# Seven eighths of the output projection moved into the last pair of a hybrid decoder step (RWKV-7 and gated linear attention, 8 cores)

## The chip, the cores and the metric

The kernel runs on the 8 cores of one Trainium2 chip, each core on its own. The metric is the device time of the slowest core in microseconds (us). Every core computes one eighth of the prompt's tokens at the output (128 tokens, "own" tokens) and one of the 8 samples, but runs the recurrences over the whole prefix that its tokens need.

## The reference

One layer, one step, width 1024, in float32:

```python
xn = rmsnorm(h)
proj = xn @ w_in                     # r, k, v, decays, rates, GLA q, k, v, gates
a = rwkv7(...)                       # 16 heads of 64, state [64 x 64] per head
b = gla(...)                         # 4 heads of 128 x 256
merged = sigmoid(gate_a) * a + sigmoid(gate_b) * b
h = h + merged @ w_o                 # the output projection, 1024 x 1024
g, u = split(rmsnorm(h) @ ffn_w_gu)  # 1024 x 5632
h = h + (silu(g) * u) @ ffn_w_down   # 2816 x 1024
y = rmsnorm(h)
```

The output projection sums over the 1024 channels of `merged`. A channel block of 128 is one pair of RWKV heads.

## The kernel before, in words

All data stands with channels on the partitions and tokens along the free axis. KT = 8 channel tiles, NP = 8 pairs of heads, NO = 129 own columns (128 prompt tokens and the sample). A matmul in float32 is two records of PE in the trace, each with a weight load (PEld), so it is four instructions.

The order is: norm, low-rank inputs, the GLA heads (`gla_head`), then the eight RWKV pairs, then the output projection, a mean square, the FFN, and a last norm. All matmuls except transposes go through the helper `mm` (L579), so that line holds nearly everything of PE.

For a pair i the work of PE has two parts. `chunk_products(i)` makes what belongs to the chunks of 64 tokens: the Gram matrices, transposes, the gate projection ("G", 8 matmuls of `own`), the head sums of the pair before ("mean", "var"), the Gram matrices of the own tokens (`own_grams`), the "bonus" sum, and the inverse of the triangular matrices by levels, which starts when `x_dense` is signalled, followed by the maps of the chunks (`AFTER`). Between these stand projections of the next pair, `keys(...)`, which are empty for the last pair. The triangular inverse has a detour: VectorE masks the Gram matrices, SP writes them to a DRAM buffer and reads the diagonal blocks back (`relay`, L447 and L450), VectorE inverts the 16x16 blocks (`block_inverses`, L1602 to L1618), SP writes them out (L453) and reads them back (L460), VectorE spreads them (L1676, `x_dense`), and the levels can begin. In the last pair POOL spreads the other factor at the same time (L554).

Then the chunk chain of pair i runs: 16 steps (`chunk_step`, from the loop over SLOTS = 32 slots, one step in each even slot). A step is two matmuls of 64x64 by 64 columns, and VectorE's update of the state (L1562) goes back into the next step. Between the steps stand the wide projections of pair i + 1 (`projection`), which the chain of the last pair doesn't have. The last two steps also make the pair's output. `head_sums` "mean" and "var" in bank 1, with `centre`, `norm_square`, `norm_root` and `merge`, turn it into the merged channels `MG[:, i, :]`, signalled by `merged`.

After the last merge, `unit(u, MG)` for u = 0..7 makes the projection: 8 matmuls for each of 8 output tiles, in banks 0 to 3 in turn (NB = 4). VectorE adds the residual (L1743, from HX, loaded by POOL's queue after the last merge), ScalarE squares, and `mean_square(0)` sums in bank 4. ScalarE takes the logarithm and exponential, VectorE scales (L1747), and the FFN's 44 units begin.

SP's queue loads all weights in order, each load waiting for its slot. For pair i it loads L, K, V, R, then runs the relay of pair i - 1, then loads G. After the last relay it loads eight `w_o` tiles and the first eight of 44 `w_gu` tiles, 512 KB each, into 16 slots `UR` (L489), which lie where the inputs `x_parts` were; later tiles wait for `unit_done`.

The queues do what the program's order says; there is no planner for the stretch of the last pair.

## Time and profile before

| what | us |
|---|---|
| median of 3 runs | 1102.77 |
| lowest and highest of them | 1099.33 and 1129.05 |
| the profiled execution | 1102.76 |
| its span, slowest core (core 3) | 1101.0 |
| spans of the other cores | 1085.6 to 1097.1 |
| mean granted clock of the cores | 0.926 to 0.941 |

The profile shows one execution. The time of an execution is 1.8 us more than the span of its slowest core, which runs from its first to its last instruction. PE is TensorE, PEld its weight loads, DVE VectorE, ACT ScalarE, POOL GpSimd, SP SyncE. A granted clock of 1.00 is 2.4 GHz, 0.50 is 1.2 GHz. What stands in square brackets at the end of a line of the timeline is the idle time of the engine just before it and what released it; "issue" means nothing that the profile shows.

### The profile page before, as it was taken

How to read it: one execution, taken by the hardware profiler on the slowest of the kernel's cores; microseconds unless marked ns; L12 is line 12 of the kernel's file. 1: busy time of each engine (PE TensorE's matmuls, PEld its weight loads, DVE VectorE, ACT ScalarE, POOL GpSimd, SP SyncE). 2: the span in 40 equal slices, each digit the busy share in tenths (PEclk: the TensorE clock that was granted, in tenths of full speed). 3: DMA queues.
4: the chain of work that ended last, by engine and by line, in shares of the span. 5: the costliest groups of instructions: out<-in, count | busy, mean ns of one | idle time of the engine just before them, and what ended most of it. 6: DMA issues, size and time to landing. Idle time of an engine off the chain costs nothing.

```text
span 1101.0 us, 27237 instructions; the slowest of 8 cores (1085.6 to 1101.0 us)
## 1 busy us (share of the span) xinstructions
PE 1000.1 (91%) x12400; PEld 888.7 (81%) x12400; DVE 471.9 (43%) x1043; ACT 321.6 (29%) x552; POOL 147.3 (13%) x86
## 2 busy tenths in 40 slices
PE   6799999998898999899899999999999947789997
PEld 3789989898798698598688688688787846689996
DVE  0933333433263564555554555565555542210001
ACT  4452423332541441441431441332323300110010
POOL 0300000001131211211311211320320210000000
PEclk9799999999899899899899799899899975699999
DMA  8310303111211111120121130130320163379641
GB/s 261 114 59 25 106 24 106 46 66 56 57 28 41 61 37 31 60 43 26 61 42 25 61 63 5 62 64 2 81 45 2 27 196 131 103 244 332 251 166 66
DMA packets 73620, 90.23 MB, mean 82 GB/s; under 512 B 54160, under 2 KB 56416, under 8 KB 71328
## 3 DMA queue, kind: packets, MB, share of 16 engines
q1 hardware_dynamic: 72416, 85.84, 25.9%
q0 software_dynamic: 1088, 2.64, 0.8%
q8 instruction: 98, 1.61, 0.6%
q14 instruction: 18, 0.15, 0.0%
HBM read 80.06 MB, written 8.40 MB: 80 GB/s over the span
## 4 chain that ended last, share of the span: by engine, by line
PE 80%; DVE 8%; issue 5%; ACT 3%; DMA 3%; SPq 1%; DVEq 0%; ACTq 0%
PE bank L579 78%; ACT phase L1069 1%; DMA phase<-in_w_glo 1%; PE bank L876 1%; DVE phase L1551 1%; DMA gram_relay<-phase 1%; DVE phase L1546 1%; DVE phase L1562 1%; DVE phase L1421 1%; DMA phase<-gram_relay 1%; ACT L1065 1%; PE bank L852 1%; SPq L410 1%; DVE phase L1712 1%; PE bank L840 0%
## 5 line engine op out<-in xcount | busy, mean ns | idle before, releaser
L579 PEld LDWEIGHTS bank<-phase 64*64 64x64 f32 (+2 forms) x4504 | 180.1, 144 | 89.6 <-issue 41.5
L579 PE MATMUL bank<-phase 64*64 64x64 f32 (+3 forms) x4504 | 223.5, 237 | 27.8 <-DVE phase L1562 17.1
L579 PE MATMUL bank<-phase,kept 64*64 64x64 f32 (+2 forms) x2368 | 212.0, 265 | 10.9 <-ACT phase L1069 7.9
L579 PEld LDWEIGHTS bank<-phase,kept 64*64 64x64 f32 (+1 forms) x2368 | 182.0, 168 | 26.4 <-issue 7.3
L579 PE MATMUL bank<-x_parts,wk_high 128*128 128x342 f32 x624 | 154.7, 331 | 14.6 <-DVE x_parts L1405 10.2
L579 PE MATMUL bank<-kept 128*128 128x129 f32 (+3 forms) x752 | 135.0, 319 | 17.7 <-ACT phase L1069 8.4
L579 PEld LDWEIGHTS bank<-kept 128*128 128x128 f32 (+1 forms) x752 | 101.8, 200 | 32.4 <-DVE kept L1672 8.2
L579 PEld LDWEIGHTS bank<-x_parts,wk_high 128*128 128x128 f32 x624 | 106.6, 191 | 19.4 <-issue 10.7
L1069 ACT ACTIVATE phase<-bank,kept 128x342 f32<-128x342 f32 (+2 forms) x120 | 62.0, 536 | 186.7 <-PE bank L579 182.3
L579 PE MATMUL bank<-kept,phase 64*64 64x64 f32 (+2 forms) x2072 | 93.8, 231 | 20.0 <-issue 19.5
L579 PE MATMUL bank<-x_parts,wv_high 128*128 128x342 f32 x384 | 106.5, 362 | 0.0
L579 PEld LDWEIGHTS bank<-kept,phase 64*64 64x64 f32 (+2 forms) x2072 | 86.3, 146 | 24.1 <-issue 22.4
L579 PE MATMUL bank<-wv_high,x_parts 128*128 128x256 f32 (+1 forms) x544 | 100.3, 284 | 1.6 <-ACT phase L1149 1.6
L579 PE MATMUL bank<-x_parts,wk_low 128*128 128x342 f32 x312 | 100.5, 322 | 0.0
L1069 ACT ACTIVATE phase<-phase 128x1025 f32<-128x1025 f32 (+4 forms) x93 | 76.8, 836 | 80.0 <-DVE phase L1756 37.7
L1069 ACT ACTIVATE phase<-bank 128x512 f32<-128x512 f32 (+1 forms) x102 | 45.3, 478 | 144.3 <-PE bank L579 94.4
L579 PEld LDWEIGHTS bank<-wv_high,x_parts 128*128 128x128 f32 (+1 forms) x544 | 80.9, 182 | 3.5 <-ACT phase L1149 2.0
L579 PE MATMUL bank<-wv_low,x_parts 128*128 128x256 f32 (+1 forms) x288 | 79.2, 280 | 0.0
L579 PEld LDWEIGHTS bank<-x_parts,wv_high 128*128 128x128 f32 x384 | 67.9, 203 | 5.7 <-issue 0.5
L1562 DVE SCALAR_TENSOR_TENSOR phase<-bank,phase 128x64 f32<-128x64 f32 x128 | 36.0, 282 | 78.0 <-PE bank L579 76.7
L579 PE MATMUL bank<-x_parts,wv_low 128*128 128x342 f32 x192 | 64.4, 335 | 0.0
L579 PEld LDWEIGHTS bank<-x_parts,wk_low 128*128 128x128 f32 x312 | 59.5, 191 | 0.0
(150 smaller groups left out, 959.6 us busy)
## 6 DMA issues: line engine op xcount, KB each, us to landing
kept<-in_w_gu SPq DMA_DIRECT2D x44, 512.0 KB, 18.7
kept<-in_w_pair SPq DMA_DIRECT2D x32, 512.0 KB, 4.8
kept<-in_w_d SPq DMA_DIRECT2D x8, 1408.0 KB, 9.4
kept<-in_w_gla SPq DMA_DIRECT2D x8, 1024.0 KB, 6.9
phase<-in_xT SPq DMA_DIRECT2D x8, 513.0 KB, 8.6
kept<-in_w_gla SPq DMA_DIRECT2D x8, 512.0 KB, 6.4
gram_relay<-phase SPq DMA_DIRECT2D x16, 256.0 KB, 3.9
kept<-in_w_o SPq DMA_DIRECT2D x8, 512.0 KB, 9.1
```

The costliest lines, as they stand in the source:

```text
L410: sp.dma_start(GPAR, glapar[:, :]).then_inc(par_loaded, 16)
L579: return nc.tensor.matmul(out, lhsT, rhs, start=start, stop=stop)
L852: last = nc.tensor.transpose(bank[QUERIES_BANK[hf]][:, c * CR:(c + 2) * CR], AR0[:, cc:cc + 2, :].rearrange("p c t -> p (c t)"), IDF)
L876: last = nc.tensor.transpose(bank[TOKENS_BANK[m]][:, c * P:(c + 1) * P], src[:, (4 * (m % 2) + c) * P:(4 * (m % 2) + c + 1) * P], IDF)
L1065: nc.scalar.add_instruction(mybir.InstLoadActFuncSet(name=nc.get_next_instruction_name(), act_func_set_id=which, ins=[], outs=[]))
L1069: return nc.scalar.activation(out, in_, func, bias=bias, scale=scale)
L1421: ins = V_.scalar_tensor_tensor(dst[:, c0:c0 + m], bank[b][:, 0:m], rest, t0[:, c0:c0 + m], ALU.mult, ALU.add)
L1546: V_.scalar_tensor_tensor(K, K, par1(P_KK), EM, ALU.mult, ALU.mult).then_inc(kk_ready, 1)
L1551: V_.tensor_tensor(AR0, K[:, 0:T].rearrange("p (c t) -> p c t", t=CR), EP[:, :, 0:CR], ALU.mult).then_inc(ar_ready, 1)
L1562: V_.scalar_tensor_tensor(SS[(c + 1) % 2], bank[3][:, 0:HD], DC[:, c:c + 1], NS[:, c, :], ALU.mult, ALU.add).then_inc(s_ready, 1)
L1712: last = V_.tensor_tensor(of_parity(NS, hf), src, each(decay, CR), ALU.mult)
```

## The change

The projection is a sum over pairs, so its part for pairs 0 to 6 can be made before the last pair is merged. The change issues these 7 x 8 = 56 of the 64 matmuls (`out_parts`) in the second part of the last pair: output tiles 0, 1, 2 over pairs 0 to 5 ahead of `own_grams` (18 matmuls), tiles 3, 4 over the same pairs behind it (12), tile 5 (6) and then tiles 0 to 5 for pair 6 (6) behind the "bonus" sum, and tiles 6, 7 over pairs 0 to 6 in the chunk chain, one matmul in each odd slot from 3 to 29 (14). They add up in three banks with up to three tiles of 129 columns each: bank 0 (tiles 0 to 2), bank 1 (3 to 5), bank 4 (6, 7). After the last merge eight matmuls remain, in three groups, each of which signals `out_done`.

For bank 1 to be free, the last pair's head sums go to bank 2 (`sums_bank`), and the mean square goes to bank 7. The `w_o` tiles get places of their own (`OT`): the pair's K, V, R and G weights, two of the split K weights and two of the slots of `UR`. SP loads tiles 0 to 4 after G of the last pair, as these places come free, and 5 to 7 and HX in the middle of the last relay, ahead of the wait for `blocks_ready`. The slots `UR` now hold `w_gu` tiles alone: 14 are loaded after the relay, the last two when the projection is done. HX lies where the own inputs XO were. Weight semaphores of the GLA part and of the pairs are shared (`weights_loaded`), so the waits on them count on by GH. Not shown below are the lines that only follow from this: the semaphores' names and counts, `sums_bank(i)` in place of 1 on ScalarE and VectorE, bank 7 in place of 4 for the mean square, and unit numbers without KT.

```diff
@@ -93,7 +93,11 @@
         if i:
             jobs += [(("mean", i - 1), (1,)), (("var", i - 1), (1,))]
         jobs += [(("G", i), ONE), (("bonus", i), ONE)]
-    return jobs + [(("mean", NP - 1), (1,)), (("var", NP - 1), (1,))]
+    return jobs + [(("mean", NP - 1), (2,)), (("var", NP - 1), (2,))]
+
+
+def sums_bank(i):
+    return 2 if i == NP - 1 else 1
 
 
 def numbered(jobs):
@@ -115,7 +119,10 @@
 LOW = {key: n + 1 for n, key in enumerate(SPLITS[2:])}
 
 NU, ND, NB = 16, 4, 4
-UNITS = KT + 2 * FT
+UNITS = 2 * FT
+OUT_GROUPS = ((0, (0, 1, 2)), (1, (3, 4, 5)), (4, (6, 7)))
+OUT_LOADED = (8, 9, 10)
+LOADED_AHEAD = [16] * KT + [16 * len(units) for b, units in OUT_GROUPS] + [0] * (NU - KT - 3)
 
 
 SLOTS = 2 * NC
@@ -315,7 +322,10 @@
         DR = [at(wb_at + F * j, F) for j in range(ND)]
         assert wb_at + ND * F <= par_at
         o = PHASE
-        H, HX, X2, SQ = [at(take(KT * NO), KT, NO) for _ in range(4)]
+        OT = [at(a, D) for a in (wb_at + W_K, wb_at + W_V, wb_at + W_R, ws_at, ws_at + D, wb_at + W_G,
+                                 xh_at + 14 * D, xh_at + 15 * D)]
+        HX = at(xo_at, KT, NO)
+        H, X2, SQ = [at(take(KT * NO), KT, NO) for _ in range(3)]
         HID = at(take(FT * NO), FT, NO)
         RS = at(take(NO), NO)
 
@@ -439,7 +451,11 @@
                     sp.wait_ge(g_clear, 1)
                     sp.dma_start(GA2[0:16, :], w_gla2[0, :, :]).then_inc(gw_loaded["A2"], 16)
 
-            def relay(i):
+            def out_tile(u):
+                sem_ = slot_loaded[OUT_LOADED[u // 3]]
+                sp.dma_start(OT[u], w_o[u, :, :]).then_inc(sem_, 16)
+
+            def relay(i, meanwhile=None):
 
                 sp.wait_ge(gram_ready, i * 2 + 2)
                 for e in range(2):
@@ -449,6 +465,8 @@
                 sp.wait_ge(relay_g, i * 32 + 32)
                 sp.dma_start(GB_, gram_dram[:].rearrange("(q x) -> q x", x=PITCH)[:, 0:16 * CR]
                              .rearrange("q (r t) -> q r t", t=CR)[:, :, 0:16]).then_inc(relay_b, 16)
+                if meanwhile:
+                    meanwhile()
                 sp.wait_ge(blocks_ready, i + 1)
                 sp.dma_start(inv_dram[:].rearrange("(q x) -> q x", x=512), XI.rearrange("p r x t -> p (r x t)")
                              ).then_inc(relay_x, 16)
@@ -479,15 +497,32 @@
                     relay(before)
                     sp.wait_ge(done[2], JOB[2, ("G", before)])
                 pair_part(i, "G", W_G, W_LORA)
-            relay(NP - 1)
-
-            sp.wait_ge(done[2], JOB[2, ("V", NP - 1)])
+
+            sp.wait_ge(pair_lo, 2 * NP - 1)
+            out_tile(0)
+            sp.wait_ge(pair_lo, 2 * NP)
+            out_tile(1)
+            sp.wait_ge(r_done, NP)
+            out_tile(2)
+            sp.wait_ge(done[2], JOB[2, ("K", NP - 1)])
+            out_tile(3)
+            out_tile(4)
+
+            def last_out_tiles():
+                sp.wait_ge(done[2], JOB[2, ("G", NP - 1)])
+                for u in (5, 6, 7):
+                    out_tile(u)
+                sp.dma_start(HX, xo.rearrange("k p n -> p k n")).then_inc(h_loaded, 16)
+
+            relay(NP - 1, last_out_tiles)
+
             for u in range(UNITS):
+                if u == NU - 2:
+                    sp.wait_ge(out_done, len(OUT_GROUPS))
                 if u >= NU:
                     sp.wait_ge(unit_done, u - NU + 1)
-                src = w_o[u, :, :] if u < KT else w_gu[(u - KT) // 2, :, (u - KT) % 2 * D:((u - KT) % 2 + 1) * D]
-                sp.dma_start(UR[u % NU], src).then_inc(u_loaded[u % NU], 16)
-                if u == NU + KT:
+                sp.dma_start(UR[u % NU], w_gu[u // 2, :, u % 2 * D:(u % 2 + 1) * D]).then_inc(u_loaded[u % NU], 16)
+                if u == NU:
                     for m in range(ND):
                         sp.dma_start(DR[m], w_d[m, :, :]).then_inc(d_loaded[m], 16)
             for m in range(ND, KT):
@@ -564,7 +599,6 @@
             pool.dma_start(wkvs[:, :, :], SW).then_inc(sw_stored, 16)
             pool.wait_ge(merged, NP)
             pool.wait_ge(s_stored, 16 * NP)
-            pool.dma_start(HX, xo.rearrange("k p n -> p k n")).then_inc(h_loaded, 16)
 
         def token_place(c, e):
 
@@ -814,6 +848,19 @@
                 pe.wait_ge(out_of[b], JOB[b, job] - 1)
                 mm(bank[b][:, 0:NO], BONES, src, True, True).then_inc(done[b], 1)
 
+            def out_parts(units, kts, stop=False):
+
+                for u in units:
+                    b, of_bank = OUT_GROUPS[u // 3]
+                    c = u % 3 * NO
+                    for kt in kts:
+                        last = mm(bank[b][:, c:c + NO], OT[u][:, kt * P:kt * P + P], MG[:, kt, :],
+                                  u % 3 == 0 and kt == 0, stop and u == of_bank[-1])
+                return last
+
+            def out_loaded(g):
+                pe.wait_ge(slot_loaded[OUT_LOADED[g]], LOADED_AHEAD[OUT_LOADED[g]])
+
             def chunk_products(i):
                 for m in range(3):
                     projection(i, SPREAD + m)
@@ -921,10 +968,22 @@
                     pe.wait_ge(var_sq, i)
                     head_sums(("var", i - 1), OS)
                 keys(range(KT))
+                if i == NP - 1:
+                    pe.wait_ge(merged, NP - 2)
+                    out_loaded(0)
+                    out_parts((0, 1, 2), range(NP - 2))
                 own_grams()
                 keys(range(KT, 2 * KT))
+                if i == NP - 1:
+                    pe.wait_ge(out_of[1], JOB[1, ("var", NP - 2)])
+                    out_loaded(1)
+                    out_parts((3, 4), range(NP - 2))
                 pe.wait_ge(rkr, i + 1)
                 head_sums(("bonus", i), RK, 2)
+                if i == NP - 1:
+                    out_parts((5,), range(NP - 2))
+                    pe.wait_ge(merged, NP - 1)
+                    out_parts(range(6), (NP - 2,))
                 keys(KEYS_FIRST)
                 keys(range(3 * KT, 4 * KT))
 
@@ -1006,28 +1065,29 @@
                     if s % 2 == 0:
                         chunk_step(i - 1, s // 2)
                     sample_step(i - 1, s)
+                    if i == NP and s % 2 and s >= 3:
+                        if s == 3:
+                            out_loaded(2)
+                        if s < 2 * 2 * (NP - 1) + 3:
+                            u, kt = 6 + (s - 3) // 2 // (NP - 1), (s - 3) // 2 % (NP - 1)
+                            out_parts((u,), (kt,))
                     for m in range(HEAD, SPREAD):
                         if i < NP and SLOT[m] == s:
                             projection(i, m)
                 if i < NP:
                     chunk_products(i)
             pe.wait_ge(o_ready, NP)
-            head_sums(("mean", NP - 1), O)
+            head_sums(("mean", NP - 1), O, 2)
             pe.wait_ge(var_sq, NP)
-            head_sums(("var", NP - 1), OS)
+            head_sums(("var", NP - 1), OS, 2)
 
 
             def taken(u):
 
-                if u < KT:
-                    pe.wait_ge(h_ready, u + 1)
-                elif (u - KT) % 2 == 0:
-                    pe.wait_ge(silu_ready, (u - KT) // 2 + 1)
-                else:
-                    pe.wait_ge(hid_ready, (u - KT) // 2 + 1)
+                pe.wait_ge(hid_ready if u % 2 else silu_ready, u // 2 + 1)
 
             def unit(u, x):
-                pe.wait_ge(u_loaded[u % NU], 16 * (u // NU + 1 + (u % NU < KT)))
+                pe.wait_ge(u_loaded[u % NU], 16 * (u // NU + 1) + LOADED_AHEAD[u % NU])
                 if u >= NB:
                     taken(u - NB)
                 for kt in range(KT):
@@ -1037,15 +1097,15 @@
             def mean_square(n):
                 for kt in range(KT):
                     pe.wait_ge(sq2, n * KT + kt + 1)
-                    last = mm(bank[4][:, 0:NO], ONES, SQ[:, kt, :], kt == 0, kt == KT - 1)
+                    last = mm(bank[7][:, 0:NO], ONES, SQ[:, kt, :], kt == 0, kt == KT - 1)
                 last.then_inc(ms_done, 1)
 
             pe.wait_ge(merged, NP)
-            for u in range(KT):
-                unit(u, MG)
+            for b, units in OUT_GROUPS:
+                out_parts(units, (NP - 1,), True).then_inc(out_done, 1)
             mean_square(0)
             pe.wait_ge(xn2_ready, KT)
-            for u in range(KT, UNITS):
+            for u in range(UNITS):
                 unit(u, X2)
             for m in range(KT):
                 pe.wait_ge(d_loaded[m % ND], 16 * (m // ND + 1))
@@ -1739,17 +1802,17 @@
             dve.wait_ge(h_loaded, 16)
 
             for m in range(KT):
-                dve.wait_ge(unit_done, m + 1)
-                V_.scalar_tensor_tensor(H[:, m, :], bank[m % NB][:, 0:NO], 0.5, HX[:, m, :], ALU.mult, ALU.add
+                dve.wait_ge(out_done, m // 3 + 1)
+                V_.scalar_tensor_tensor(H[:, m, :], bank[OUT_GROUPS[m // 3][0]][:, m % 3 * NO:(m % 3 + 1) * NO], 0.5, HX[:, m, :], ALU.mult, ALU.add
                                         ).then_inc(h_ready, 1)
             dve.wait_ge(ms_rs, 1)
             for kt in range(KT):
                 V_.scalar_tensor_tensor(X2[:, kt, :], H[:, kt, :], GAINS[:, 1, kt:kt + 1], RS, ALU.mult, ALU.mult
                                         ).then_inc(xn2_ready, 1)
             for ft in range(FT):
-                dve.wait_ge(unit_done, KT + 2 * ft + 2)
+                dve.wait_ge(unit_done, 2 * ft + 2)
                 dve.wait_ge(silu_ready, ft + 1)
-                V_.tensor_tensor(HID[:, ft, :], bank[(KT + 2 * ft + 1) % NB][:, 0:NO], HID[:, ft, :], ALU.mult
+                V_.tensor_tensor(HID[:, ft, :], bank[(2 * ft + 1) % NB][:, 0:NO], HID[:, ft, :], ALU.mult
                                  ).then_inc(hid_ready, 1)
             for m in range(KT):
                 dve.wait_ge(down_done, m + 1)
```

## Rows read from the trace of the kernel before

**Rows 1.** The page: clock by slice, instruction queue, chain, a weight load

```profile
PEclk9799999999899899899899799899899975699999
...
q8 instruction: 98, 1.61, 0.6%
...
PE 80%; DVE 8%; issue 5%; ACT 3%; DMA 3%; SPq 1%; DVEq 0%; ACTq 0%
...
L579 PEld LDWEIGHTS bank<-kept 128*128 128x128 f32 (+1 forms) x752 | 101.8, 200 | 32.4 <-DVE kept L1672 8.2
```

**Rows 2.** Windows of 20 us, PE: length, busy (records), clock, DMA share, GB/s

```profile
870.00:890.00 20.00, 11.91 (x208) 0.90 0.27 50
890.00:910.00 20.00, 12.58 (x314) 0.76 0.92 289
...
1000.00:1020.00 20.00, 20.00 (x182) 1.00 1.00 330
```

**Rows 3.** Timeline of PE: start, us, engine, line, operation, records

```profile
874.80 1.95 PE L579 MATMUL bank<-kept 128*128 128x129 f32 x16
...
887.51 0.77 PE L579 MATMUL bank<-kept 128*128 128x129 f32 x2 [6.35 <-ACT phase L1069]
893.75 3.68 PE L579 MATMUL bank<-kept,phase 64*64 64x64 f32 x64 [5.47 <-issue]
...
910.99 0.58 PE L579 MATMUL bank<-phase 64*64 64x64 f32 x6 [4.22 <-issue]
...
929.43 0.48 PE L579 MATMUL bank<-phase 64*64 64x64 f32 x4 [0.90 <-DVE phase L1562]
929.84 0.69 PE L579 MATMUL bank<-kept,phase 128*128 128x64 f32 x2
...
930.88 0.48 PE L579 MATMUL bank<-phase 64*64 64x64 f32 x4
...
938.82 0.48 PE L579 MATMUL bank<-phase 64*64 64x64 f32 x4 [0.39 <-DVE phase L1562]
...
944.58 0.80 PE L579 MATMUL bank<-kept 128*128 128x129 f32 x2 [1.18 <-DVE kept L1580]
...
949.49 16.80 PE L579 MATMUL bank<-kept 128*128 128x129 f32 x128 [2.51 <-DVE kept L1595]
...
971.11 11.06 PE L579 MATMUL bank<-phase,kept 128*128 128x129 f32 x82 [3.03 <-DVE phase L1747]
```

**Rows 4.** Windows of 2 us, PE: length, busy (records), clock, DMA share, GB/s

```profile
922.00:924.00 2.00, 2.00 (x43) 0.50 0.00 0
...
954.00:956.00 2.00, 2.00 (x19) 0.96 0.59 47
970.00:972.00 2.00, 0.89 (x4) 0.81 0.09 35
```

**Rows 5.** Timeline of DVE: the bonus product and x_dense

```profile
888.32 0.29 DVE L1674 TENSOR_TENSOR kept<-bank,phase 128x129 f32<-128x129 f32 x1 [1.00 <-PE bank L579]
892.42 1.23 DVE L1676 TENSOR_TENSOR kept<-phase,kept 128x1024 f32<-128x1024 f32 x1 [3.81 <-DMA phase<-inverse_relay]
```

**Rows 6.** Timeline of SP's queue: block inverses out, w_o tiles

```profile
885.11 0.33 SPq L453 DMA_DIRECT2D inverse_relay<-phase  x1
...
888.50 6.80 SPq L489 DMA_DIRECT2D kept<-in_w_o  x8
```

**Rows 7.** Timeline of DVE on core 0: two chain steps

```profile
921.66 0.28 DVE L1562 SCALAR_TENSOR_TENSOR phase<-bank,phase 128x64 f32<-128x64 f32 x1 [0.58 <-PE bank L579]
...
922.45 0.28 DVE L1562 SCALAR_TENSOR_TENSOR phase<-bank,phase 128x64 f32<-128x64 f32 x1 [0.34 <-PE bank L579]
```

**Rows 8.** Window of 2 us on core 0, PE

```profile
922.00:924.00 2.00, 1.09 (x12) 0.69 0.00 0
```

**Rows 9.** Timeline of ACT: output of the last pair, mean square's logarithm

```profile
943.44 0.33 ACT L1266 COPY kept<-bank 128x64 f32<-128x64 f32 x2 [26.12 <-PE bank L579]
...
968.11 0.37 ACT L1069 ACTIVATE phase<-bank,kept 128x129 f32<-128x129 f32 x1 [1.15 <-PE bank L579]
```

More of the change, by code:

```diff
@@ L351, in hybrid_step @@
         g_stored = sem("gla_stored")
-        pw = {part: sem(f"pair_weights_{part}_loaded") for part in "LKRVG"}
+        pw = weights_loaded
         p_start = sem("pair_buffers_free")
@@ L1089, in pair_high @@
                     job = JOB[2, (part, i - 1)]
-                    weight_high((part, i), WKH if part == "K" else WVH, src, D, pw[part], i * 16 + 16, done[2], job)
+                    weight_high((part, i), WKH if part == "K" else WVH, src, D, pw[part], (GH + i) * 16 + 16, done[2], job)
                 elif part == "K":
-                    weight_high((part, i), WKH, src, D, pw[part], 16, done[2], JOB[2, ("g K", GH - 1)])
+                    weight_high((part, i), WKH, src, D, pw[part], GH * 16 + 16, done[2], JOB[2, ("g K", GH - 1)])
                 else:
-                    weight_high((part, i), WVH, src, D, pw[part], 16, g_vps, GH * (NG + 1))
+                    weight_high((part, i), WVH, src, D, pw[part], GH * 16 + 16, g_vps, GH * (NG + 1))
             tables(LN_EXP)
@@ L1269, in norm_square @@
             def norm_square(i):
-                act.wait_ge(out_of[1], JOB[1, ("mean", i)])
+                b = sums_bank(i)
+                act.wait_ge(out_of[b], JOB[b, ("mean", i)])
                 f(OS, O, ACT.Square).then_inc(var_sq, 1)
             def norm_root(i):
-                act.wait_ge(done[1], JOB[1, ("var", i)])
-                f(OS, bank[1][:, 0:NO], ACT.Ln, EPS[1], 1.0 / HD).then_inc(out_of[1], 1)
-                act.wait_ge(out_of[1], JOB[1, ("var", i)])
+                b = sums_bank(i)
+                act.wait_ge(done[b], JOB[b, ("var", i)])
+                f(OS, bank[b][:, 0:NO], ACT.Ln, EPS[1], 1.0 / HD).then_inc(out_of[b], 1)
+                act.wait_ge(out_of[b], JOB[b, ("var", i)])
                 f(OS, OS, ACT.Exp, scale=-0.5).then_inc(dev_ready, 1)
@@ L1357, in _ @@
             for ft in range(FT):
[L1358 to L1359 removed]
+                act.wait_ge(unit_done, 2 * ft + 1)
+                f(HID[:, ft, :], bank[2 * ft % NB][:, 0:NO], ACT.Silu).then_inc(silu_ready, 1)
             tables(LN_EXP)
@@ L1584, in centre @@
                 dve.wait_ge(o_ready, i + 1)
-                dve.wait_ge(done[1], JOB[1, ("mean", i)])
-                V_.scalar_tensor_tensor(O, bank[1][:, 0:NO], -1.0 / HD, O, ALU.mult, ALU.add).then_inc(out_of[1], 1)
+                b = sums_bank(i)
+                dve.wait_ge(done[b], JOB[b, ("mean", i)])
+                V_.scalar_tensor_tensor(O, bank[b][:, 0:NO], -1.0 / HD, O, ALU.mult, ALU.add).then_inc(out_of[b], 1)
             def merge(i):
```

16 lines of the change are left out of this document (8 added, 8 removed).

## The prediction

> **What bounds the kernel now.** I read the page first. The chain that ended last is 80% PE, and the granted clock of the 40 slices is 8 to 10 tenths but for one place, slices 34 to 36, with 7, 5, 6 [rows 1]. So the kernel is bound by TensorE nearly everywhere, and the one stretch where it may not be is the last pair and what follows it. I work on core 3, the slowest, whose trace the page shows.
>
> The windows say how far PE is from full there: of 20 us it has 11.9 and 12.6 in 870 to 910, and all 20 at clock 1.00 in the FFN [rows 2]. The timeline of PE then gives the order of work of the last pair [rows 3]: the gate projection (it ends at 876.75), an idle 6.35 us until the "bonus" sum at 887.51, an idle 5.47 us until the inverse levels start at 893.75, a stall of 4.22 us ahead of 910.99 that nothing in the profile released, the chunk chain from 929 to 943.4, two head sums, and from 949.49 the whole output projection, dense: 128 records in 16.80 us, so 64 matmuls of two records each. Then the mean square, 3.03 us of idle, and the FFN.
>
> **What a moved matmul costs.** In the FFN 182 records take 20.00 us at clock 1.00 [rows 2]: 0.110 us a record, 0.22 us a matmul of 129 columns; at half clock twice that, 0.44. The 64 matmuls would be 14.1 us at full clock; they take 16.8 because the clock comes up only at about 954: 0.96 in 954 to 956 [rows 3, 4].
>
> **Part 1: 42 matmuls ahead of x_dense.** 18 go before own_grams, 12 before "bonus", 12 behind it: 42 x 0.22 = 9.2 us at full clock. The two idle stretches hold 6.35 + 5.47 = 11.8 us [rows 3]. From about 880.7 (the idle began at 881.2, behind some 0.5 us of own_grams) PE does 18 (4.0 us, to 884.7), own_grams (to 885.2), 12 (2.6, to 887.8), bonus, 12 (2.6, to 890.7). It then idles 3.0 us instead of 5.5, and x_dense still waits for the same load: VectorE starts it at 892.42, when the inverse blocks have landed [rows 5]. Is anything late for it? VectorE is busy with the block inverses until 885.1, when SP stores them [rows 6], and turns to own_grams' banks then: they are ready at 885.2 instead of 881.2. Behind them on VectorE stand the merge of pair 6 and the bonus product, done at 888.6 before, with 3.8 us to the landing of the load [rows 5]. So Part 1 costs 0. If the clock were at half in all of it, 42 x 0.44 = 18.5 us would not fit in 11.8: +6.7. I leave that out of the sum: PE comes there from dense work, and now stays dense to 890.7, and the clock's falls that I found have idle time ahead of them. A gain is possible: the 64 records at 893.75 take 3.68 us [rows 3]; at twice the clock they would take half, and some 3 us go over the first two rounds. But behind the 3.03 us of idle ahead of 971.11 the clock was 0.81 in the window and the FFN began slow [rows 3, 4], and 3.0 us of idle remain here. Bounds -3 and +6.7; I take 0.
>
> **Part 2: SP's queue and the loads.** Tiles 0 to 4 are issued while pair 6 ends, where earlier pairs loaded their next K, V and R; tiles 5 to 7 and HX (2.1 MB) after the gate job at 876.75, at about 0.85 us an issue (8 took 6.80), so to 880.3. Behind them in SP's queue stands the store of the inverse blocks, issued at 885.11 when VectorE has them [rows 6]: it is not held. At the 289 GB/s of the loaded stretch [rows 2] 2.1 MB take 7 us, to about 884 or 885: the relay's stretch of 885.11 to 892.42 just misses them, 2 us late if it doesn't. The fourteen w_gu tiles issued behind the relay press on it as the w_o tiles did. POOL's queue only loses the load of HX. Tile 5 is needed at 885.2, 8 us behind its issue. FFN's loads: 14 of its 16 slots are full long before, the other two wait for the projection, and are used 14 units (25 us) on. Bounds 0 and +2, I take 0.
>
> **Part 3: the unexplained stall.** The 4.22 us ahead of 910.99 come with DMA at 92% busy in 890 to 910 [rows 2, 3]; the page has a queue of kind "instruction" with 98 packets for 1.61 MB, 16 KB each [rows 1]. So I read it as PE waiting for its code behind the weight tiles. The change issues 14 tiles in place of 16 here and moves 42 matmuls x 4 instructions = 168 instructions in front, so the boundary falls elsewhere in the same loaded stretch. Bounds: -4.2 (gone) and +4.2 (one more such). I take 0.
> The Trainium skill ("Runtime: NRT & Kernel Launch", section "Instruction fetch mechanics") says that code is refilled in 16 KiB blocks of 256 instructions while the current one runs, and that this is mostly hidden. The block size agrees with the 16 KB of the page; that it is hidden does not agree with my reading of the 4.22 us [rows 3]. By that rule Part 3 would be 0 at both ends, and the rival (b) below would lose most of its chance.
>
> **Part 4: 14 matmuls in the chunk chain.** A chain step at half clock is 0.48 us of PE behind 0.39 us of idle [rows 3], 0.87 us in all. A filler starts 0.41 us after the step's own start (929.43 to 929.84), where 128x128 weights follow 64x64 ones; the fillers there (two matmuls, of 64 columns) make a step of 1.45 us (929.43 to 930.88), so about 0.5 each [rows 3]. With 129 columns: 0.41 + 0.44 + about 0.14 to change back = 0.99, against 0.87: +0.12 a step, 14 steps +1.7 us. At full clock the same parts give some 0.3 + 0.22 + 0.1 = 0.6 (an estimate from those at half clock), within the step's 0.79 (921.66 to 922.45 on core 0 [rows 7]), so it costs nothing, and the step itself is 0.08 shorter.
> Which clock? Core 0, whose chain begins at 920, had 0.69 in 922 to 924, so it came in at full clock [rows 8]; core 3 was at 0.50 before it [rows 4]. What stood ahead of each fall that I found is PE with idle time in it, and the fillers take up the idle time of the chain. I think it likelier than not that they keep or bring back the full clock on most cores: then -0.08 x 14 = -1.1, the last step and the pair's output (2.0 us to 943.44, where ScalarE starts [rows 9]) -0.7, and one head sum -0.4 (0.80 each [rows 3]). Sum of Part 4: -2.2 warm, +1.7 cold. Bound above, every filler whole and serial: 14 x 0.80 = +11.2.
>
> **Part 5: the tail.** Before: projection from 949.49, the logarithm of the mean square at 968.11 [rows 3, 9]: 18.6 us. After: 8 matmuls remain, in groups of 3, 3, 2, at half clock since the 6 us ahead of them are sparse (two head sums): groups done at 1.3, 2.6, 3.5 us. An operation of VectorE on 128x129 is 0.29 [rows 5], a square of ScalarE is taken for 0.3; HX is loaded ahead. The last H is done at 4.3, its square at 4.6. The mean square's 8 matmuls follow from 3.5: cold all through they end at 7.0; if the clock rises 4.6 us after the dense work began, as it did before (949.5 to 954), at about 5.8. I take 5.9 with the way to ScalarE: 18.6 - 5.9 = **-12.7**. Bounds: -11.5 (cold) and -15.3 (8 matmuls at full clock; the squares then end last, at 3.2). The pause of 3 us and the cold start of the FFN come as before; 44 units and 8 down tiles stay PE bound at 1.00.
>
> **Sum**, against the profiled execution (1102.76 us, span 1101.0; the median of the runs is 1102.77): 0 + 0 + 0 - 2.2 - 12.7 = -14.9: **1088 us**, -1.4%.
>
> **The rivals.**
> (a) The chain stays at half clock and the fillers lengthen it: +1.7 - 12.7 = -11.0: 1092. For it: 0.50 in 922 to 924 on core 3, where PE is busy 2.00 of 2 [rows 4]. Against it: other work is added just there.
> (b) The code stall goes away with the shifted boundary, or the clock holds over the shorter idle: another -3 to -5 on the forecast: 1084. For it: the idle at 888 to 894 halves. Against it: 3.0 us of idle were enough elsewhere.
> (c) Slower: the fillers are not hidden at all. Each adds its isolated 0.80 us [rows 3] and its two weight loads in front, 0.20 each by their mean [rows 1], on the path from one chunk to the next: 14 x 1.20 = +16.8; with the tail's -12.7 it is 1107. It decides from 0.91 us a filler on. Against it: the row with two fillers in a step of 1.45 us gives 0.3 each over 0.87.
> (d) The change doesn't do what it says: tiles and HX hold up the inverse blocks, and the PE gap is only moved: +2 to +7 of the 7 us that 2.1 MB take, on the forecast 1090 to 1095.
>
> **How the numbers follow.** Forecast 0.47, (a) 0.30, (b) 0.12, (c) 0.03, (d) 0.08. The forecast's own range is 1085 to 1091. The whole range leaves out (c), the far end of (b) and little of (d): 1081 to 1097. A measurement of this kernel tells about 2% from no change, 22 us: faster than 1080.7 needs (b) in full and a warm tail, 0.07; slower by over 2% is beyond even (c), 0.02; within 2% 0.91.
>
> **What would show it.** Right: 84 records of PE in the old idle stretches from 881 to 891; x_dense and the start of the levels where they were; chain steps at 0.79 or less at clock 1.00; 16 records of projection behind the last merge, and some 6 us from there to the logarithm. Wrong: chain steps of 1 us or more; a start of the levels later by over 1 us; a PE stall of over 5 us behind the weight tiles; FFN windows with PE under 20 of 20.

## The result, and the profile after

| | before | after |
|---|---|---|
| median of 20 runs, us | 1104.8 | 1097.42 |
| lowest, us | 1099.33 | 1091.92 |
| the profiled execution, us | 1102.76 | 1095.32 |
| its span, slowest core | 1101.0 (core 3) | 1093.5 (core 0) |

The ratio is 0.9919, with a 95% interval of 0.9901 to 0.9938: 0.8% faster, clearly more than nothing and well under the 1.4% of the forecast. On the forecast's base of 1102.77 us that is 1093.8 us: outside the forecast's own 1085 to 1091, inside the whole range of 1081 to 1097, and nearest to the 1092 of rival (a). The medians are over all 20 runs; the ratio leaves out the slow ones, in which the cores of a die run longer at a lower granted clock.

Two profiled executions of this kernel can't be compared by one core each, as the cores differ by 15 us among themselves. So the timelines of all eight cores were cut at the same seven events, and the pieces averaged. The events, on SP's and VectorE's timelines: the issue of the diagonal block load in the last relay, the issue of the inverse store, the start of VectorE's spreading of the inverses (x_dense), the first and the last state update of the last pair's chain, the end of the last merge, and the start of VectorE's scaling of the FFN's input.

| piece, mean of 8 cores, us | before | after | change |
|---|---|---|---|
| start to the diagonal block load of the last relay | 870.6 | 872.5 | +1.8 |
| to the store of the inverses | 9.95 | 10.5 | +0.6 |
| to x_dense | 7.1 | 7.2 | +0.1 |
| to the first state update of the chain | 32.9 | 30.8 | -2.0 |
| the chain, first to last state update | 13.4 | 17.3 | +3.9 |
| to the end of the last merge | 6.6 | 6.6 | 0 |
| the tail, to the scaling of the FFN's input | 19.2 | 6.7 | -12.4 |
| to the end | 132.4 | 131.6 | -0.9 |
| span | 1092.2 | 1083.2 | -9.0 |

The first row carries noise of several us (it runs from 863 to 877 us over the cores of one execution), the pieces behind it much less. The tail gave what was expected of it; the chunk chain took a third of it back.

The view of all cores of the changed kernel (span and mean granted clock):

```profile
core 0: 1093.5 us, clock 0.927
...
core 3: 1078.2 us, clock 0.937
...
core 6: 1075.3 us, clock 0.945
```

The timeline of PE on its slowest core, 0, against [rows 3]:

```profile
881.62 4.41 PE L613 MATMUL bank<-kept 128*128 128x129 f32 x38
...
886.35 2.95 PE L613 MATMUL bank<-kept 128*128 128x129 f32 x24
890.95 3.14 PE L613 MATMUL bank<-kept 128*128 128x129 f32 x26 [1.65 <-ACT phase L1129]
897.93 3.68 PE L613 MATMUL bank<-kept,phase 64*64 64x64 f32 x64 [3.85 <-issue]
...
904.58 2.84 PE L613 MATMUL bank<-phase 64*64 64x64 f32 x90 [0.97 <-issue]
907.20 0.22 PE L613 MATMUL bank<-kept,phase 64*64 64x64 f32 x1
907.25 0.22 PE L613 MATMUL bank<-phase 64*64 64x64 f32 x1
907.26 1.15 PE L613 MATMUL bank<-kept,phase 64*64 64x64 f32 x31
908.85 0.38 PE L613 MATMUL bank<-kept,phase 64*64 64x64 f32 x5 [0.45 <-DVE phase L1755]
911.06 0.97 PE L613 MATMUL bank<-kept,phase 64*64 64x64 f32 x26 [1.83 <-issue]
...
936.85 0.48 PE L613 MATMUL bank<-phase 64*64 64x64 f32 x4
937.26 0.80 PE L613 MATMUL bank<-kept 128*128 128x129 f32 x2
937.99 0.48 PE L613 MATMUL bank<-phase 64*64 64x64 f32 x4
...
952.67 3.81 PE L613 MATMUL bank<-kept 128*128 128x129 f32 x16 [2.50 <-DVE kept L1658]
956.27 2.87 PE L613 MATMUL bank<-phase,kept 128*128 128x129 f32 x16
962.17 20.03 PE L613 MATMUL bank<-phase,kept 128*128 128x129 f32 x165 [3.04 <-DVE phase L1810]
```

What to see. The first three rows are the 42 matmuls (88 records, as a head sum and the bonus sum are among them) in the old idle time, at full clock; 3.85 us of idle are left ahead of the levels. On this core the levels still start at half clock (64 records in 3.68 us); on cores 1 and 2, with 2.1 and 3.0 us of idle left, the clock holds and they take 2.08, while core 6, with 2.1, loses it. Over the whole stretch from the start of the levels to the chain the mean granted clock rose from 0.81 to 0.88 in the mean of the cores, with as much stall as before; the -2.0 us of the table may be that. Stalls that nothing released stand at 904.58 and 911.06, as one stood at 910.99 before. Count the records between the starts of these two rows: 90 + 1 + 1 + 31 + 5 = 128. Each has its weight load, so 256 instructions lie from one stall to the next. Counted from the start of the program, the PE records at which the long stalls stand are the 10,623rd, 10,751st and 10,879th in the kernel before and the 10,622nd, 10,750th and 10,878th in the changed one, on every core that has them, though 84 records were put in ahead of them: the stalls belong to a place in the code's length, not to a matmul. A chain step is now 936.85 to 937.99 = 1.14 us, where it was 0.87, and the filler in it starts 0.41 us behind the step, as forecast. The projection behind the last merge is 16 records instead of 128, and from its start to that of the FFN pass 9.5 us instead of 21.6.

The clock, in windows of 2 us on the same core (length, PE busy and records, clock, DMA share, GB/s):

```profile
926.00:928.00 2.00, 2.00 (x77) 1.00 0.04 8
928.00:930.00 2.00, 0.91 (x11) 1.00 0.00 0
930.00:932.00 2.00, 2.00 (x15) 0.72 0.00 0
932.00:934.00 2.00, 2.00 (x13) 0.50 0.00 0
944.00:946.00 2.00, 2.00 (x31) 0.50 0.00 0
```

It comes to the chain at 1.00 and loses it in the first steps, and stays at 0.50 to the chain's end. Ahead of the fall PE has idle time: where the chain starts it waits 1.09 us for VectorE (0.91 us busy in 928 to 930), and on every core of the changed kernel the same wait stands there. From then on the records leave no gap, but a record's length is not all stream: the filler that stands alone is shown with 0.80 us, where a matmul of this size takes 0.44 in a dense stream at half clock. On all eight cores the clock is at 0.50 from 4 us behind the first step at the latest, and the chain takes 16.8 to 18.2 us.

Two more rows are new. In the chain of pair 6, behind the issue of w_o tiles 3 and 4, PE of core 0 waits for nothing that the profile shows; every core has this row, with 1.1 to 1.7 us, at the same PE record, and no core of the kernel before has it:

```profile
840.13 0.33 PE L613 MATMUL bank<-phase 64*64 64x64 f32 x2 [1.41 <-issue]
```

And the diagonal blocks, loaded at 876.61 with tiles 5 to 7 issued from 878.12, reach VectorE only at 881.49, 4.9 us on; on core 3 before it was 2.8 (875.31 to 878.13). It is as late on core 7 (4.7 us), and at most 3.3 on the other six:

```profile
881.49 0.38 DVE L1665 TENSOR_TENSOR phase<-kept,phase 128x128 f32<-128x128 f32 x1 [2.34 <-DMA phase<-gram_relay]
```

### The profile page after: what moved, and what is told of

It is laid out like the page before. It is cut to its first block, busy times and chain, and to the rows that moved or that the text cites. A ratio compares the mean times of both kernels' runs of the same rounds, so it can differ in the third digit from the quotient of the medians.

```text
span 1093.5 us, 27232 instructions; the slowest of 8 cores (1075.3 to 1093.5 us)
## 1 busy us (share of the span) xinstructions
PE 1006.0 (92%) x12400; PEld 887.3 (81%) x12400; DVE 466.1 (43%) x1043; ACT 321.1 (29%) x552; POOL 146.0 (13%) x85
## 4 chain that ended last, share of the span: by engine, by line
PE 76%; DVE 8%; DMA 6%; issue 4%; ACT 3%; SPq 1%; DVEq 0%; ACTq 0%
PE bank L613 75%; DMA kept<-in_w_gu 2%; DMA gram_relay<-phase 1%; ACT phase L1129 1%; DMA phase<-in_w_glo 1%; DMA phase<-gram_relay 1%; DVE phase L1613 1%; PE bank L923 1%; DVE phase L1608 1%; DVE phase L1483 1%; ACT L1125 1%; SPq L422 1%; PE bank L899 0%; DVE phase L1775 0%; DVE phase L1624 0%
## 5 line engine op out<-in xcount | busy, mean ns | idle before, releaser
L613 PEld LDWEIGHTS bank<-phase 64*64 64x64 f32 (+2 forms) x4504 | 175.8, 141 | 80.8 <-issue 44.8
L613 PE MATMUL bank<-phase 64*64 64x64 f32 (+3 forms) x4504 | 218.6, 234 | 14.7 <-issue 4.5
L613 PE MATMUL bank<-phase,kept 64*64 64x64 f32 (+2 forms) x2368 | 214.5, 266 | 11.2 <-DMA kept<-in_consts 6.8
L613 PE MATMUL bank<-kept 128*128 128x129 f32 (+3 forms) x752 | 147.7, 334 | 12.4 <-DVE phase L1483 3.2
L613 PEld LDWEIGHTS bank<-kept 128*128 128x128 f32 (+1 forms) x752 | 106.3, 205 | 29.3 <-issue 6.7
L613 PE MATMUL bank<-x_parts,wv_high 128*128 128x342 f32 x384 | 102.0, 349 | 0.0
L613 PEld LDWEIGHTS bank<-x_parts,wv_high 128*128 128x128 f32 x384 | 64.6, 194 | 5.4 <-issue 0.5
L613 PE MATMUL bank<-x_parts,wv_low 128*128 128x342 f32 x192 | 62.2, 324 | 0.0
```

What stands on the lines that cost most here:

```text
L613: return nc.tensor.matmul(out, lhsT, rhs, start=start, stop=stop)
```

## The experiments

The pieces of each, cut and averaged as above (us; stall is the sum of PE's waits without a releaser from the start of the levels to the chain, per core; ratio is to the kernel before, timed beside it):

| run | to x_dense | x_dense to chain | of it stall | chain | tail | to the end | ratio (95% interval) |
|---|---|---|---|---|---|---|---|
| before | 7.1 | 32.9 | 4.7 | 13.4 | 19.2 | 132.4 | 1 |
| the change | 7.2 | 30.8 | 4.8 | 17.3 | 6.7 | 131.6 | 0.9919 (0.9901 to 0.9938) |
| e1_early56 | 7.7 | 29.9 | 4.8 | 13.4 | 6.6 | 130.9 | 0.9896 (0.986 to 0.9933) |
| e2_tail22 | 7.3 | 31.0 | 4.6 | 12.8 | 9.7 | 131.4 | 0.990 (0.9869 to 0.9931) |
| e3_held_gu | 6.4 | 23.3 | 0.05 | 17.4 | 7.0 | 132.4 | 0.9829 (0.980 to 0.9858) |
| e4_held_34 | 7.1 | 30.9 | 5.2 | 17.1 | 7.0 | 132.3 | 0.9901 (0.9875 to 0.9927) |
| e5_combo | 7.4 | 23.2 | 0.4 | 13.4 | 6.9 | 130.6 | 0.9781 (0.972 to 0.9841) |
| e6_combo_late | 8.0 | 23.6 | 0.5 | 13.2 | 7.1 | 131.6 | 0.9796 (0.9707 to 0.9886) |
| e7_before_held | 6.0 | 24.8 | 0.07 | 13.2 | 22.7 | 133.0 | 0.9928 (0.9882 to 0.9975) |
| e9_early_held | 7.3 | 23.2 | 0.3 | 13.0 | 6.9 | 140.9 | 0.9819 (0.9785 to 0.9852) |
| e10_before_held_hx | 6.5 | 24.7 | 0 | 13.1 | 19.8 | 142.2 | 0.9919 (0.9894 to 0.9944) |

**e1_early56: no filler in the chain, all 56 matmuls ahead of x_dense.**

```diff
-OUT_GROUPS = ((0, (0, 1, 2)), (1, (3, 4, 5)), (4, (6, 7)))
+OUT_GROUPS = ((0, (0, 1, 2)), (1, (3, 4, 5)), (2, (6, 7)))
...
                     out_parts(range(6), (NP - 2,))
+                    out_loaded(2)
+                    pe.wait_ge(out_of[2], JOB[2, ("bonus", i)])
+                    out_parts((6, 7), range(NP - 1))
...
-                    if i == NP and s % 2 and s >= 3:
-                        ...
```

The last pair's head sums go to bank 4, with a counter of their own.

> The 14 matmuls of tiles 6 and 7 leave the chunk chain and go behind the other 12 ahead of x_dense, into bank 2, once the bonus product has been read; the last pair's head sums go to bank 4. Theory (the fillers cost 0.27 us a chain step, since the chain runs at half clock with or without them): the chain, first to last state update, falls from 17.3 us (mean over the cores) to 13.0 to 13.8; the levels start within 0.5 us of where they did, since PE idled 2.1 to 3.9 us there and 14 x 0.22 = 3.1; ratio to the kernel before 0.988. If the shorter idle also keeps the clock, the start of the levels is at 1.00 and another 2 to 3 us go: 0.986. Rival (the chain was longer for another reason, such as the shifted code or bank 4): the chain stays above 16 us and the ratio is 0.992 to 0.995.

The chain is back at 13.4 us, and x_dense comes 0.5 us later behind the store of the inverses. On core 1 the levels start like this:

```profile
894.70 6.19 PE L614 MATMUL bank<-kept 128*128 128x129 f32 x54 [0.46 <-ACT phase L1128]
902.04 2.08 PE L614 MATMUL bank<-kept,phase 64*64 64x64 f32 x64 [1.15 <-issue]
```

The last filler ends at 900.89, so 1.15 us of idle are left, and the 64 records that took 3.68 us take 2.08: the clock holds, here and on the other seven cores. Yet x_dense to chain is only 1.0 us shorter. (e5 against e3 shows 0.1 there, but in e3 six of eight cores start the levels at full clock already.) The ratio moved by 0.002 where 0.004 to 0.006 were expected: the intervals of this run and of the change overlap, so the chain's 3.9 us rest on the pieces, not on the timing.

**e2_tail22: the 14 behind the last merge.**

```diff
             for b, units in OUT_GROUPS:
+                if units[0] == 6:
+                    out_loaded(2)
+                    out_parts(units, range(NP - 1))
                 out_parts(units, (NP - 1,), True).then_inc(out_done, 1)
...
-                    if i == NP and s % 2 and s >= 3:
-                        ...
```

> The 14 matmuls of tiles 6 and 7 over pairs 0 to 6 leave the chain and stand behind the last merge, with the 8. Theory (fillers cost 3.9 us in the chain): the chain is at 13.4 us, the tail grows by 14 x 0.22 to 0.44 = 3.1 to 6.2 us, so placing them in the chain is worth nothing or up to 2.3 us: ratio 0.991 to 0.994. Rival (the fillers are hidden and the chain is long for another reason): the chain stays near 17 us and the whole is 3 to 6 us slower than the change: 0.995 to 0.998.

The chain is 4.5 us shorter and the tail 3.0 longer. The 14 matmuls in the chain cost no less than at the very place that they were taken from: the part of the change in the chunk chain is worth nothing, and the 42 ahead of x_dense are all of the gain. This too rests on the pieces; the intervals of the two ratios overlap.

**e3_held_gu: the weight tiles wait for the last chunk map.**

```diff
             relay(NP - 1, last_out_tiles)

+            sp.wait_ge(after_done, NP * len(AFTER))
             for u in range(UNITS):
```

> The fourteen w_gu tiles wait until the last chunk map of the last pair is made (one more wait on SP), so that they load beside the chain instead of beside the levels. Theory (PE waits for its code behind the weight tiles, 3.4 to 7.8 us a core): the stalls without a releaser between the start of the levels and the chain are under 0.5 us in sum, x_dense comes about 1 us sooner, x_dense to chain falls from 30.8 to 24 to 27 us, the tiles still land before the FFN, whose part stays at 131 to 132 us: ratio 0.984 to 0.987. Rival (the stalls belong to PE's program and not to the load): they stay, ratio 0.991 to 0.993. Rival (the tiles come too late): the FFN part grows and the ratio is over 0.992.

Nine tenths of a per cent for one wait, and here the interval (up to 0.9858) lies clear of the change's (from 0.9901). On its slowest core, 2, PE goes from the levels to the maps without a gap but those of VectorE:

```profile
895.43 2.08 PE L614 MATMUL bank<-kept,phase 64*64 64x64 f32 x64 [1.64 <-issue]
897.45 4.22 PE L614 MATMUL bank<-phase 64*64 64x64 f32 x127
...
903.11 1.15 PE L614 MATMUL bank<-kept,phase 64*64 64x64 f32 x32 [0.44 <-DVE phase L1756]
904.09 2.11 PE L614 MATMUL bank<-phase 64*64 64x64 f32 x64
906.03 1.10 PE L614 MATMUL bank<-kept,phase 64*64 64x64 f32 x32
...
910.73 1.90 PE L614 MATMUL bank<-phase 64*64 64x64 f32 x67 [0.79 <-DVE phase L1771]
```

The window of 20 us there, with DMA share 0.10 in place of 0.92 [rows 2]:

```profile
890.00:910.00 20.00, 17.11 (x474) 1.00 0.10 16
```

Of the 7.5 us that x_dense to chain lost, 4.7 are the stalls themselves, and the other 2.8 go with the half clock that stood beside them: on six of the eight cores it is 1.00 throughout here. The relay's load of the inverses is 0.8 us faster too. The FFN part grew by 0.8 us, within what the runs vary; the tiles are early enough.

That what PE waits for is its code can be read from the trace itself, where each 16 KB packet of the instruction queue has its time. On core 0 of the changed kernel such packets run from 902.35 to 903.23 and from 908.72 to 909.61, and PE goes on at 904.58 and 911.06. So it is at every stall of over 0.5 us behind x_dense, 17 in the kernel before and 19 in the changed one: a packet has landed 1.2 to 1.6 us before PE goes on. The packets themselves took no longer than with the tiles held back (median in this stretch 0.96 us in the changed kernel, 1.01 in e3), so their transfer is not what got slower: they start late.

**e4_held_34: tiles 3 and 4 later.**

```diff
-            sp.wait_ge(done[2], JOB[2, ("K", NP - 1)])
+            sp.wait_ge(done[2], JOB[2, ("N", NP - 1)])
             out_tile(3)
```

> w_o tiles 3 and 4 are issued after the job N of the last pair instead of after its K, some 15 us later. Theory (the same wait for code behind weight tiles makes the stall of 1.1 to 1.7 us that every core has in the chain of pair 6, 5 to 6 us behind these loads): the stall is gone or under 0.3 us, and the profile is 1.2 us shorter there: ratio 0.9905 to 0.9915, which the timing can hardly tell from the change, but the stall's row can. Rival: the stall stays in its place at 1.1 us or more.

The row of 1.1 to 1.7 us in the chain of pair 6 is gone on all eight cores. The loads have moved 15 us on, to where PE's matmuls are wide and one instruction lasts long. The timing can't tell it, as said.

**e5_combo: e1, e3 and e4 together.** The diff is the sum of the three.

> All three: the 14 matmuls ahead of x_dense (as in the first run), the fourteen w_gu tiles held until the last chunk map (third), w_o tiles 3 and 4 after job N (fourth). Theory (three separate costs that add up): chain 13.4 us, no stall without a releaser behind x_dense, x_dense to chain at 23 us or, as the levels now start at full clock, 21 to 22; against the third run alone 3.9 + 1 us less: ratio 0.977 to 0.980. Rival (the gains overlap, since the chain's slack hid something of the load or the clock falls elsewhere): 0.982 to 0.984, no better than the third run alone.

0.9781, the lowest ratio of all, though its interval meets those of e3, e6 and e9: the longer chain is gone and the stalls nearly (0.4 us). The pieces add up, but for one: from the inverse store to x_dense it takes 1.0 us longer than in e3 (7.4 against 6.4), as it was 0.5 longer in e1 than in the change. Why is open. The interval of the ratio is wide.

**e6_combo_late: tiles 5 to 7 and HX behind the diagonal blocks.**

```diff
             def last_out_tiles():
                 sp.wait_ge(done[2], JOB[2, ("G", NP - 1)])
+                sp.wait_ge(relay_b, NP * 16)
```

> As the one before, and w_o tiles 5 to 7 and HX wait until the diagonal blocks of the relay have landed. Theory (on two of eight cores of the changed kernel the diagonal blocks came 2 us late behind these tiles; from their issue to the store of the inverses it is 10.5 us in the mean against 9.95 before): this stretch falls back to 9.8 to 10.0 on every core. Rival (these loads then meet the store and load of the inverses instead): that stretch grows from 6.4 us to 7 or more and nothing is gained: same ratio within 0.002 as the run before it.

The theory fails: the stretch to the inverse store is 10.6 us, as in e5. On core 3 it is 12.1 and the blocks take 5.1 us to reach VectorE, though tiles 5 to 7 of this core were issued only when they had landed. So a core's own tiles 5 to 7 are not what delays its diagonal blocks, here at least; what does is open, and the stretch is longer in every kernel with the change's loads (10.1 to 10.9 us in the mean) than in those without (9.95 to 10.0). As the rival said, nothing is gained: the stretch to x_dense grew by 0.6.

**e7_before_held: the kernel before with the hold alone.**

```diff
-            sp.wait_ge(done[2], JOB[2, ("V", NP - 1)])
+            sp.wait_ge(after_done, NP * len(AFTER))
             for u in range(UNITS):
```

> The kernel before, with only its sixteen tiles (w_o and w_gu) held until the last chunk map; the projection is not moved. Theory (the stall behind the weight tiles was there before the change and costs the same): the 4.7 us of stall and the slow levels go, x_dense to chain falls from 32.9 us to 24 to 25, the w_o tiles land during the chain: ratio 0.991 to 0.993, and what the moved projection is worth beside it stays at 0.8 to 1.0%. Rival (w_o lands late, or other loads fill the gap): the tail grows by over 2 us, ratio 0.995 or more.

x_dense to chain falls by 8.1 us, but the tail grows by 3.5. VectorE's timeline on core 0 says why:

```profile
944.53 0.89 DVE L1743 SCALAR_TENSOR_TENSOR phase<-bank,phase 128x129 f32<-128x129 f32 x4 [12.03 <-DMA phase<-in_xo]
```

HX, issued after the last merge, now lies behind the weight tiles, and PE ran out of its four banks. It is so on cores 0 to 3, with tails of 23.9 to 26.5 us; on cores 4 to 7 the tail took 19.2 to 20.5. The change loads HX early, which before it would have bought nothing.

**e10_before_held_hx: the same, and HX early.**

```diff
+            sp.wait_ge(done[2], JOB[2, ("G", NP - 1)])
+            sp.dma_start(HX, xo.rearrange("k p n -> p k n")).then_inc(h_loaded, 16)
             sp.wait_ge(after_done, NP * len(AFTER))
...
-        H, HX, X2, SQ = [at(take(KT * NO), KT, NO) for _ in range(4)]
+        HX = at(xo_at, KT, NO)
+        H, X2, SQ = [at(take(KT * NO), KT, NO) for _ in range(3)]
```

> The kernel before with its sixteen tiles held until the last chunk map, and HX loaded behind the last relay from SP's queue into the place of XO, as the change does; the projection is not moved. In the run with the held tiles alone VectorE waited 12 us for HX behind the weight tiles and the tail grew from 19.2 to 22.7 us. Theory (only HX was late): the tail is 18 to 19.5 us, x_dense to chain 24 us; against the run with the held tiles alone 3.5 us less, ratio 0.988 to 0.990, so that the order of the loads alone is worth more than the moved projection. Rival (w_o itself lands late): the tail stays at 21 us or more, ratio 0.992 or more.

The tail is 19.8 us, so HX was most of what was late. The ratio, 0.9919, missed the expected 0.988 to 0.990. The three pieces that it is about give 8.2 us less behind x_dense, 0.6 less to it and 0.7 more in the tail: 8 us of 1111.7, or 0.993. The expectation had taken 3.5 us off the ratio of e7, which its interval did not know that well. So the order of the loads alone gives about as much as the moved projection alone, 0.8%.

**e8_double: every filler of the chain twice.**

```diff
                             out_parts((u,), (kt,))
+                            if kt:
+                                out_parts((u,), (kt,))
```

> Every filler of the chain but the first of each tile is issued twice (its product is added twice, so tiles 6 and 7 of the projection come out too large). Theory (a chain step at half clock is 0.41 us to the filler's start, the filler and its weights 0.73): a second one adds its stream alone, 0.43 us, or 0.6 with its weights: the step is 1.57 to 1.75 us, the chain 22.5 to 25 us, and the clock stays at 0.50 in spite of denser work. Rival (denser work brings the clock back): the chain is 17 us or shorter, with a clock over 0.8 in its second half.

Two steps on core 3, at half clock, the first with one filler and the second with two:

```profile
934.93 0.48 PE L613 MATMUL bank<-phase 64*64 64x64 f32 x4
...
936.07 0.48 PE L613 MATMUL bank<-phase 64*64 64x64 f32 x4
936.48 1.23 PE L613 MATMUL bank<-kept 128*128 128x129 f32 x4
937.64 0.48 PE L613 MATMUL bank<-phase 64*64 64x64 f32 x4
```

1.14 and 1.57 us: the second filler adds 0.43, its stream alone. So the first one's 0.73 is 0.43 of stream and 0.30 to go back to the chain's matmuls, which is where the forecast had 0.14. On six cores the chain took 21.8 to 23.6 us, at half clock in spite of the denser work. But on cores 1 and 7 it took 13.9, with as many fillers, since their clock never fell. Core 7, windows of 5 us:

```profile
915.00:920.00 5.00, 5.00 (x50) 1.00 0.00 0
920.00:925.00 5.00, 5.00 (x46) 1.00 0.01 3
```

and its steps, with two fillers in 0.90 us (918.55 to 919.45), where a bare step at full clock was 0.79 [rows 7]:

```profile
918.55 0.33 PE L613 MATMUL bank<-phase 64*64 64x64 f32 x4
918.81 0.71 PE L613 MATMUL bank<-kept 128*128 128x129 f32 x4
919.45 0.33 PE L613 MATMUL bank<-phase 64*64 64x64 f32 x4
```

At full clock the fillers are all but free, as forecast. In the changed kernel, core 3 has two steps with one filler each before its clock falls, 0.71 and 0.79 us:

```profile
919.31 0.33 PE L613 MATMUL bank<-phase 64*64 64x64 f32 x4
919.57 0.49 PE L613 MATMUL bank<-kept 128*128 128x129 f32 x2
920.02 0.33 PE L613 MATMUL bank<-phase 64*64 64x64 f32 x4
920.29 0.49 PE L613 MATMUL bank<-kept 128*128 128x129 f32 x2
920.81 0.41 PE L613 MATMUL bank<-phase 64*64 64x64 f32 x4
```

The question was only whether the clock holds, and with the change's one filler a step it held on none of eight cores, nor in e3 and e4.

**e9_early_held: e5 without e4.** The diff is that of e1 and e3.

> The 14 matmuls ahead of x_dense and the w_gu tiles held, w_o tiles 3 and 4 as in the change. It splits the combined run. Theory (the parts add up, tiles 3 and 4 are worth 1.2 us): chain 13.4 us, x_dense to chain 23 us, the stall of 1.1 to 1.7 us in the chain of pair 6 back; ratio 0.979 to 0.982, within 0.003 of the combined run (0.978). Rival (the combined run owed its lead to tiles 3 and 4): 0.983 or more, as with the held tiles alone.

0.9819, where the theory had 0.979 to 0.982, with the stall in pair 6's chain back (0.9 to 1.5 us on every core). But the timing decides nothing between the two readings: the intervals of e3, e5 and e9 overlap (0.9829, 0.9781, 0.9819). What the pieces say, 4 us for the chain and about 1 for tiles 3 and 4, is not contradicted; that the combined run is 0.5% ahead of e3 is not shown by the timing.

## Why the prediction was right or wrong

**Part 1 (42 matmuls for nothing): right.** They run at full clock in the old idle time, and 2.1 to 3.9 us of idle remain on the cores where 3.0 were forecast. The possible gain behind it, the levels at full clock, was put at 0 to -3 and taken as 0. The change brought it on two cores, and x_dense to chain became 2.0 us shorter in the mean with a higher mean clock; where e1 brought it on all eight, another 1.0 us went.

**Part 2 (the loads cost 0, at most 2): missed, towards its upper end.** Tiles 3 and 4 bring 1.1 to 1.7 us of stall into pair 6's chain, which e4 removes, and the diagonal blocks come 2 us late on two of eight cores, +0.6 in the mean, from a cause that e6 leaves open. The text had compared these loads with those of earlier pairs, where no stall stands, and had put the risk at the relay alone. But the risk of Part 3 applied here as well: this stall too ends 1.3 to 1.6 us behind the landing of a packet of code.

**Part 3 (the stall is PE's code behind the weight tiles; 0 net): right, and the more valuable reading.** The sum was 4.7 us before and 4.8 after. e3 shows that the load causes it: with DMA idle the stalls fall to 0.05 us. That they are code follows from where they stand, 256 instructions apart and at the same count from the program's start once 84 records had been put in, and from the packet of code that lands 1.2 to 1.6 us ahead of each end. The Trainium skill ("Runtime: NRT & Kernel Launch", section "Instruction fetch mechanics") gives just this block, 256 instructions or 16 KiB, and the trace agrees with it to the record. The Trainium skill calls the fetch mostly hidden: with the tiles held back it is (0.05 us in e3), and under them it cost 7.5 us a core in the mean, with the half clock beside it.

**Part 4 (the chain, -2.2): this is the step that failed.** It was a choice between two clocks, and the likelier was taken to be the full one, because the fillers take up PE's idle time. On all eight cores the clock fell to 0.50 within the chain's first steps. The fillers do not stand in the 1.09 us of idle at its start, and behind them they did not bring the clock back. The other branch, rival (a), was the one that came, and its price was too small: +1.7 forecast, +3.9 measured, as a step is 0.41 + 0.73 = 1.14 us and not 0.99; the way back from 128x128 weights to the 64x64 ones takes 0.30, not 0.14 (e8). The small price came from extrapolation: [rows 3] has a step with fillers at half clock, 1.45 us, but no way back of its own.

**Part 5 (the tail, -12.7): right.** -12.4 in the mean. The remaining 16 records took 3.81 us at half clock where 3.5 were forecast. On core 0 from the projection's start to the logarithm pass 6.5 us (952.67 to 959.18) where 5.9 were forecast.

The sum then reads -12.4 + 3.9 + 0.6 for the relay, -2.0 behind x_dense, +1.8 ahead of it and -0.9 in the FFN: -9.0, where -14.9 was forecast. Of the difference of 5.9, Part 4 is 6.1. That the other terms cancel (+0.3, +0.6, -2.0, +1.8 and -0.9) is luck: the last two lie within what the cores and runs vary, and the -2.0 was not in the sum.

**The rivals.** (a) came, at a higher price. (b) had two halves: the stall gone did not come, the clock held over the shorter idle came on two cores. e3 shows that (b) was put too small at 3 to 5 us: 7.5 were to be had there, 4.7 of them stall. (c) needed 0.91 us a filler; they cost 0.27. (d) looks to have come in part, with blocks 2 us late on two cores, but e6 speaks against the tiles as their cause. Of the signs of being wrong that the prediction named, chain steps of 1 us or more came.

## What to carry to other kernels

Work moved into the gaps of a latency-bound chain was all but free here at full clock alone; take the price of a moved matmul at both levels, with the way back, and prefer a gap in which the engine waits for a transfer. And look at what a burst of weight loads runs beside: PE needed 16 KB of code for every 64 float32 matmuls (128 records with their weight loads), small or large, and behind 7 MB of tiles it waited for it. The tiles had time to spare: on core 0 of the changed kernel the fourteen were in by 920 (DMA share 0.01 in 920 to 925), 42 us ahead of the FFN, and held until 916 on core 2 of e3 they still came in time. So one wait on the loading queue gave as much as the whole moved projection. Both together gave 1.7% (e3), and 2.2% (interval 1.6 to 2.8) with the chain's fillers and tiles 3 and 4 moved too (e5).

## What the runs showed of the hardware that was not expected

The clock fell in the first steps of the chain, 1 to 3 us behind its first state update in the changed kernel, and with the records then leaving PE no gap it stayed at 0.50 to the chain's end. In e8, 26 matmuls of fillers did not bring it back on six cores; on two it never fell, with the same program and the same 1.09 us of idle at the chain's start. What decides this was not found.

PE's code came late behind the bulk loads, though its packets, once under way, took no longer than in e3 (0.96 us against 1.01).

Beside e9 and e10 the kernel before took 1111.7 us. In e9 the FFN of core 0 ran at a granted clock of 0.87 with 161 records in 20 us, where 1.00 and 182 stand in [rows 2], and the part to the end took 141 us instead of 132; the other cores of e9 and all of e10 had 0.85 to 0.94 in that stretch:

```profile
1000.00:1020.00 20.00, 20.00 (x161) 0.87 0.85 304
```

The ratios are to runs beside them and don't carry this; the absolute times do.
